# Gate units of 512 columns, issued row block by row block, in a two-layer mixer kernel

## The edit

A pair of gate chunks was eight units (2 chunks x 2 channel blocks x 2 token halves) of 320 columns. It becomes five units of 512 columns: four that take 128 channels by the 512 latent tokens, and one that takes the 128 context tokens as the stationary side against the 512 channels of both chunks. Each row block of a gate pass is a step of its own, and so are the three passes of the branch product. `spread` places side steps by matmul columns and no longer by list entries. Loads, roundings and subtractions count columns over gate units; a gate chunk's delay goes from 2 to 1, and so a subtraction stands right behind its rounding. The first token tile of `merged` is turned by eight transposes into `TP` and rounded from there. The second `tg` buffer moves into `catb`, and `gate_bc` to another part of `work`.

```diff
+TICK = 5120
+        self.seg = (0, KT)
+def columns(s):
+    if not isinstance(s, Step) or s.kind not in ("pass", "ztok", "zfeat", "gate", "bseg", "branch"):
+        return 0
+    u = s.of if s.kind == "pass" else s
+    width = 512 if u.kind in ("gate", "bseg", "branch") else HALF if u.kind == "zfeat" else CW * (1 + u.pi)
+    return (2 if s.kind in ("bseg", "branch") else s.seg[1] - s.seg[0]) * (width + 32)
 def spread(main, side):
-        upto = (i + 1) * len(side) // len(main)
+        done += sum(columns(x) for x in m)
+        upto = done * len(side) // total
...
-        def gates(i, pi, q):
-            c = chunk(l, "w_mgate", i * DM + q * CW, branch=i)
-            return c, [[Step("gate", l=l, n=c.n, blk=b, half=h),
-                        Step("branch", l=l, n=c.n, blk=b, half=h, j=2 * q + b, pi=pi)]
-                       for b in range(2) for h in range(2)]
+        def gates(i, pi):
+            out = []
+            for p in range(2):
+                qs = [2 * p, 2 * p + 1] if n_chunk[0] % 2 == 0 else [2 * p + 1, 2 * p]
+                ca, cb = (chunk(l, "w_mgate", i * DM + q * CW, branch=i) for q in qs)
+                own = lambda c, q, b: (c, [Step("gate", l=l, n=c.n, blk=b), Step("branch", l=l, n=c.n, blk=b, j=2 * q + b, pi=pi)])
+                both = (None, [Step("gate", l=l, n=ca.n, blk=2, c=cb.n), Step("branch", l=l, n=ca.n, blk=2, c=cb.n, j=4 * p, pi=pi)])
+                for k, (c, u) in enumerate([own(ca, qs[0], 0), own(ca, qs[0], 1), both, own(cb, qs[1], 0), own(cb, qs[1], 1)]):
+                    steps = []
+                    for q in range(3):
+                        for kt in range(KT):
+                            steps.append(Step("pass", l=l, n=u[0].n, q=q, of=u[0]))
+                            steps[-1].seg = (kt, kt + 1)
+                    u[0].seg = steps.pop().seg
+                    out += [[("chunk", c, 1, 1)] * (i == 0 and k in (0, 3)) + [s] for i, s in enumerate(steps)]
+                    out += [[u[0]], [Step("bseg", of=u[1], q=0)], [Step("bseg", of=u[1], q=1)], [u[1]]]
+            return out
...
-                    at = passes + delay + int(gap * i)
-                    due += [(at, piece), (at + 1 * (delay > 1), Step("lowpart", of=piece))]
+                    at = passes + (delay + int(gap * i))
+                    due += [(at, piece), (at + (delay > 1), Step("lowpart", of=piece))]
...
-        if e.kind == "pass":
-            passes += 1
-            out += [s for at, s in due if at == passes]
+        of_gate = e.kind in ("gate", "bseg", "branch") or e.kind == "pass" and e.of.kind == "gate"
+        if of_gate or e.kind == "pass":
+            passes += columns(e) / TICK if of_gate else 1
+            out += [s for at, s in due if at <= passes]
...
-        tg = sb("tg", [P, 2, HALF])
+        tg = sb("tg", [P, 512])
+        tgs = [tg[:, :], catb[:, 512:1024]]
...
-                    for kt in range(KT):
+                    for kt in range(*seg):
...
-                        if token and s.pi:
+                        if token and (s.pi or s.kind == "gate"):
                             ins = mm(g[:, :].rearrange("p (c n) -> p c n", c=2), a[:, kt, t], b[:, 0:2, kt, :], start=first, stop=last)
...
+                        if s.blk == 2:
+                            ins = mm(BK[:, :].rearrange("p (c n) -> p c n", c=2), b[:, kt, 0:P], a[:, 0:2, KT + kt, :], start=first, stop=last)
+                        else:
+                            ins = mm(BK[:, :], a[:, w, KT + kt, c], b[:, kt, P:TOK], start=first, stop=last)
...
+                if k == "msplit" and s.t == 0:
+                    tp_free(s)
+                    pe.wait_ge(tg_used, s.before["tg"])
+                    for kt in range(KT):
+                        ins = nc.tensor.transpose(TP[:, kt * P:(kt + 1) * P], merged[:, kt, 0:P], ident)
+                    ins.then_inc(mt_done, 1)
```

More of the change, by code:

```diff
@@ L61, in __init__ @@
         self.what, self.part, self.comps, self.src, self.col, self.branch = what, part, comps, src, col, branch
+        self.seg = (0, KT)
         self.c, self.blk, self.half, self.j, self.pi, self.dest, self.b, self.k, self.q = c, blk, half, j, pi, dest, b, k, q
+def columns(s):
[4 more added lines that the diff above has]
+    return (2 if s.kind in ("bseg", "branch") else s.seg[1] - s.seg[0]) * (width + 32)
 def spread(main, side):
-    out, at = [], 0
-    for i, m in enumerate(main):
+    out, at, done, total = [], 0, 0, sum(columns(x) for m in main for x in m)
+    for m in main:
         out += m
-        upto = (i + 1) * len(side) // len(main)
+        done += sum(columns(x) for x in m)
+        upto = done * len(side) // total
         for s in side[at:upto]:
@@ L210, in make_plan @@
         p2 = [tok("w_in", D_V, "dv"), feat(D_GATE, "gate"), feat(A_GATE, "agate"), feat(A_BG, "bg")]
-        p3 = [gates(0, 0, q) for q in range(4)]
+        p3 = gates(0, 0)
         p4 = wide("w_in", (B_KV, "bkv"), (B_Q, "bq"), 4)
         p4b = [feat(B_GATE, "gate")]
-        p5 = [gates(3, 1, q) for q in range(4)]
+        p5 = gates(3, 1)
         p6 = wide("w_in", (C_K, "ck"), (C_Q, "cq"), 0)
         p6b = [tok("w_in", C_V, "cv"), feat(C_GATE, "gate")]
-        p7 = [gates(1, 2, q) for q in range(4)]
-        p8 = [gates(2, 3, q) for q in range(4)]
+        p7 = gates(1, 2)
+        p8 = gates(2, 3)
         p9 = wide("w_out", (0, ""), (CW, ""), 0) + wide("w_out", (2 * CW, ""), (3 * CW, ""), 4)
@@ L289, in make_plan @@
         body += flat(u[:3]) + spread(u[3:], key_groups(l, "D"))
-        m = units(p2) + units(p3)
+        m = units(p2) + p3
         bg = 15 + 2 * 12
@@ L303, in make_plan @@
             body += [Step("vec", l=l, br="B", t=i, part=p) for i, p in (((t - 2, 1), (t - 1, 0)) if t < NT - 1 else ((2, 1), (3, 0)) if t == NT else ()) if i >= 0]
-        m = units(p4b) + units(p5)
+        m = units(p4b) + p5
         m[0] = [("chunk", p4b[0][0], 1, 1)] + m[0][1:]
@@ L312, in make_plan @@
         body += flat(u[:33])
-        body += spread(u[33:] + units(p7), retention_groups(l))
-        u = units(p8)
+        body += spread(u[33:] + p7, retention_groups(l))
+        u = p8
         u[0] = ysplits("C") + [Step("gate_out", l=l)] + u[0]
         for t in range(NT):
-            u[2 + 7 * t] = u[2 + 7 * t] + [Step("xload", l=l, t=t)]
+            u[14 + 40 * t] = u[14 + 40 * t] + [Step("xload", l=l, t=t)]
         for c in range(2):
[L320 to L323, removed]
+            u[200 + 22 * c] = u[200 + 22 * c] + [Step("gate_in", l=l, c=c)]
+        u[223] = u[223] + [Step("msplit", l=l, t=0)]
+        body += flat(u) + [Step("msplit", l=l, t=1)]
         u = p9
@@ L368, in make_plan @@
                 load = Step("asplit", l=l, c=a, half=kh)
-                due.append((passes + delay + 1, load))
-                due += [(passes + 7 + 1 * i, Step("adav", l=l, c=a, half=kh, part=i, of=load)) for i in range(4)]
-                due += [(passes + 13 + i, Step("adas", l=l, c=a, half=i)) for i in range(2 * kh)]
+                due.append((passes + (delay + 1), load))
+                due += [(passes + (7 + i), Step("adav", l=l, c=a, half=kh, part=i, of=load)) for i in range(4)]
+                due += [(passes + (12 + i), Step("adas", l=l, c=a, half=i)) for i in range(2 * kh)]
             if c.n in nxt:
@@ L397, in number @@
                        "adat", "adav", "adas", "pieces", "raw", "pow", "es", "head", "comb", "cat", "hstat", "ysplit", "msplit", "mod",
-                       "square", "qturn", "kdecay", "ada", "asplit", "vec", "bkd", "kturn", "bturn", "rdec"), 0)
+                       "square", "qturn", "kdecay", "ada", "asplit", "vec", "bkd", "kturn", "bturn", "rdec", "mturn"), 0)
     raw_total = [0] * EARLY
@@ L437, in number @@
             s.pieces = pieces_of[s.n]
-            new = s.j if s.pi and k in ("ztok", "out") else s.n
+            ctx_pair = k == "gate" and s.blk == 2
+            new = s.j if s.pi and k in ("ztok", "out") else s.c if ctx_pair else s.n
             s.pieces = pieces_of[new]
@@ L446, in number @@
                 chunk_used[s.j] = (n["big"], 0)
+            if ctx_pair:
+                chunk_used[s.c] = (n["big"], 0)
             if k == "out":
@@ L462, in number @@
                 s.bk = n["bk"]
-                s.pieces = pieces_of[s.n]
+                s.pieces = pieces_of[s.c if s.blk == 2 else s.n]
                 n["bk"] += 1
-                chunk_used[s.n] = (chunk_used[s.n][0], n["bk"])
+                for c in (s.n, s.c)[:1 + (s.blk == 2)]:
+                    chunk_used[c] = (chunk_used[c][0], n["bk"])
             if k == "branch" and s.pi == 0:
@@ L478, in number @@
                 n["mod"] = n["tg"]
+        if k == "msplit" and s.t == 0:
+            s.tp, s.tp_h, s.tp_k, s.tp_m = n["tp"], n["hturn"], n["kturn"], 0
         if k in ("turn", "pt", "hturn", "rturn") and not (k == "turn" and s.br == "B" and s.what == "q"):
@@ L482, in number @@
             s.tp_k = n["kturn"]
+            s.tp_m = n["mturn"]
```

(93 more changed lines are left out.)

## The computation

```python
gates = jax.nn.sigmoid(h @ p["w_mgate"])              # 1024 -> 4 * 1024
for i, y in enumerate(branches):                      # four branches, 256 wide
    term = gates[..., i*D_MODEL:(i+1)*D_MODEL] * (y @ p["w_branch"][i])
    merged = term if merged is None else merged + term
out = merged @ p["w_out"]
```

## The kernel as it stood

| what | value |
|---|---|
| time, median of 3 | 1351.1 us (1351.06 to 1351.39) |
| profiled execution, first to last instruction | 1349.5 us |
| TensorE matmul busy | 1321.6 us (98%), 9325 matmuls |
| VectorE busy | 890.0 us (66%) |
| ScalarE busy | 563.4 us (42%) |
| chain that ended last | 96% TensorE |
| mean granted TensorE clock | 0.999 of full |

### One profiled run, no edit

One profiled execution on the slowest core, in us unless ns is written; L12 is line 12 of the kernel. 1 busy time (PEld: TensorE's weight loads), 2 busy tenths in 40 slices (PEclk: granted clock), 3 DMA queues, 4 the chain that ended last, 5 costly groups with the idle time before them and its releaser, 6 DMA issues.

```text
span 1349.5 us, 25256 instructions
## 1 busy us (share of the span) xinstructions
PE 1321.6 (98%) x9325; PEld 1248.2 (92%) x9325; DVE 890.0 (66%) x1825; ACT 563.4 (42%) x1256; POOL 78.2 (6%) x99
## 2 busy tenths in 40 slices
PE   5899999999999999999999999999999999999997
PEld 2899999989998999999889999999999999999986
DVE  2687786457665589857875777654766657764355
ACT  1675565234553322223354666532455423223241
POOL 1000000010000001100010000001100000001000
PEclk9999999999999999999999999999999999999999
DMA  9422212122113333365442212122220143214322
GB/s 345 157 64 67 79 40 71 64 73 92 32 33 129 106 111 102 113 176 173 153 148 63 68 40 79 41 63 78 79 71 33 57 146 111 79 40 126 127 77 78
DMA packets 102397, 127.72 MB, mean 95 GB/s; under 512 B 4140, under 2 KB 84744, under 8 KB 102280
## 3 DMA queue, kind: packets, MB, share of 16 engines
q1 hardware_dynamic: 98088, 112.47, 25.6%
q0 software_dynamic: 4192, 13.65, 3.3%
HBM read 119.80 MB, written 6.31 MB: 93 GB/s over the span
## 4 chain that ended last, share of the span: by engine, by line
PE 96%; DVE 1%; issue 1%; DMA 1%; ACT 0%; SPq 0%; POOL 0%; DVEq 0%; ACTq 0%; POOLq 0%
PE G L1615 48%; PE G L1611 15%; PE G L1613 10%; PE BK L1630 8%; PE TO L1731 3%; PE TP L1717 3%; PE S L1708 2%; PE TP L1688 1%; PE S L1710 1%; PE S L1711 1%; PE BK L1645 1%; PE TP L1676 1%; DMA early_raw<-in_w_ada 1%; PE TO L1750 1%; PE S L1664 1%
## 5 line engine op out<-in xcount | busy, mean ns | idle before, releaser
L1615 PE MATMUL G<-h_hi,w_hi 128*128 128x320 f32 x1472 | 249.8, 312 | 0.0
L1615 PE MATMUL G<-h_hi,w_lo 128*128 128x320 f32 x1472 | 248.7, 311 | 0.0
L1615 PE MATMUL G<-h_lo,w_hi 128*128 128x320 f32 x1472 | 246.6, 310 | 0.0
L1228 DVE TENSOR_TENSOR w_lo<-w_raw,w_hi 128x512 fp32r<-128x512 f32 x312 | 205.7, 685 | 49.3 <-ACT w_hi L985 48.8
L1615 PEld LDWEIGHTS G<-h_lo,w_hi 128*128 128x128 f32 x1472 | 222.9, 188 | 0.0
L1615 PEld LDWEIGHTS G<-h_hi,w_hi 128*128 128x128 f32 x1472 | 221.3, 188 | 1.2 <-issue 0.7
L1615 PEld LDWEIGHTS G<-h_hi,w_lo 128*128 128x128 f32 x1472 | 222.0, 188 | 0.0
L985 ACT ACTIVATE w_hi<-w_raw 128x512 fp32r<-128x512 f32 x312 | 181.9, 624 | 54.1 <-DMA w_raw<-in_w_branch 32.4
L1080 ACT ACTIVATE tg<-G 128x320 f32<-128x320 f32 x128 | 55.6, 434 | 214.8 <-PE G L1615 209.2
L1127 ACT ACTIVATE work<-S,neg_max 128x640 f32<-128x640 f32 (+1 forms) x120 | 85.1, 709 | 119.8 <-DVE neg_max L1422 105.9
L1338 DVE SCALAR_TENSOR_TENSOR tg<-tg,BK 128x320 f32<-128x320 f32 x96 | 46.7, 487 | 101.9 <-PE BK L1630 92.3
(11 more groups left out here) (251 smaller groups left out, 1857.4 us busy)
## 6 DMA issues: line engine op xcount, KB each, us to landing
w_raw<-in_w_mgate SPq DMA_DIRECT2D x32, 1024.0 KB, 5.4
w_raw<-in_w_in SPq DMA_DIRECT2D x29, 1024.0 KB, 5.4
w_raw<-in_w_ada SPq DMA_DIRECT2D x17, 1024.0 KB, 5.1
w_raw<-in_w_branch SPq DMA_DIRECT2D x32, 256.0 KB, 5.6
w_raw<-in_w_out SPq DMA_DIRECT2D x8, 1024.0 KB, 5.0
early_raw<-in_w_ada SPq DMA_DIRECT2D x6, 1024.0 KB, 10.6
work<-gate_rows POOLq DMA_DIRECT2D x4, 512.0 KB, 4.9
za<-in_x_prompt POOLq DMA_DIRECT2D x2, 512.0 KB, 8.0
```

The costliest lines, as they stand in the source:

```text
L1228: V.tensor_tensor(w_lo[:, s.n % 2, a:b, :], raw_rows(s), w_hi[:, s.n % 2, a:b, :].bitcast(F32), ALU.subtract).then_inc(lo_done, 1)
L1615: ins = mm(g[:, 0:HALF], a[:, w, kt, c], b[:, kt, half], start=first, stop=last)
```

## A guess before measuring

TensorE was taken to bound the kernel in the changed stages: 1351.1 - 19.5 (fewer matmuls) + 2.3 (transposes) + 1 (VectorE delay) = 1334.9, set at 1333.5 us because transposes should be cheaper; range 1326 to 1345.

## Measured

Run time stayed within half a per cent, up by 0.20%.

The changed kernel takes 1353.6 us (median of 10, 1351.9 to 1356.6) against 1351.2 us for the kernel before beside it: a ratio of 1.0020, 95% interval 1.0012 to 1.0028. It is slower by 0.2%, where 1.3% faster was forecast.

The account below looks back on a forecast made before the run.

Parts of the forecast that it names:

- The attention work that is woven in keeps its matmuls: Attention steps woven among the gate passes: their matmuls stay as they were, so no TensorE time was added for them.
- an allowance of 1 us: VectorE waiting directly behind each rounding may delay attention's reductions; 1 us was added to the sum.
- The count and the pitch: Gate units: 150 matmuls for 240 per two chunks, 226.6 ns for 146.7 apiece, 19.5 us off TensorE over both layers.
- the bound of 2.3: Eight added transposes a layer before the output projection: at most 16 x 0.147 = 2.3 us, by the 320-column pitch.
- The rounding: Weight slots refilled within 13.6 us, formerly free 17.6; five pieces need 3.1 us ScalarE, 3.4 us VectorE, so it holds.
- The rival named: 1,920 single-row-block gate passes each expose 12 ns of TensorE's sequencer: 23 us back, about 1357 us; slower given 0.08.

## Afterwards

### Why the prediction was wrong

**The main cause.** The kernel was forecast at 1333.5 us because 1,440 matmuls fewer save TensorE's fixed cost of about 13 ns each. By the pitch (the distance from one matmul's start to the next) the saving is there: the pitches sum to 18.1 us less. It was taken back by 15.6 us of new stalls (time that TensorE stands between two matmuls beyond their pitch) and 4.8 us of slightly longer pitches. TensorE stalls at steps of attention and retention that now stand where VectorE, or ScalarE, has not yet made their operands: stalls that VectorE released rose from 1.0 to 12.6 us, those that ScalarE released from 4.2 to 7.9. A new order of the list is enough for stalls of this size: given to the kernel with the old 320-column units and unchanged matmuls, it took 1365.7 us against 1351.3 (1363.1 in the execution that was profiled), with stalls of 16.4 us against 5.2. Compared with that kernel the wide units are worth 10 to 12 us; the order spent it, and 2 us more. That the stalls of the changed kernel come from the order in the same way is an inference, since the largest ones stand at other places and the wide units with most of the old order did worse still (1398.4 us).

**The step that failed** was "The attention work that is woven in keeps its matmuls", with an allowance of 1 us, worked out from no row, for VectorE's delay of attention behind the subtractions. In that term's place the trace shows 15.6 us of new stalls, some 11.5 of them released by VectorE. The matmuls stayed; the places did not. A step of attention in TensorE's list waits for VectorE and ScalarE to have done theirs, and everything behind it on TensorE waits too. In the kernel before, its places left 5.2 us of stalls. The change moved all of them and moved VectorE's subtractions as well, and the forecast did not look at what VectorE has to do ahead of each step at its new place. VectorE is 65% busy, but works in order: with 63 us of subtraction left out the changed kernel took 1345.6 us and its stalls fell from 20.8 to 12.5 us, while the same edit in the kernel before gave 1350.8 us against 1351.3. Its mean load was no measure of its lateness.

In the Trainium skill, the page "PSUM — Partial Sum Buffer", section "Engine vs sequencer instructions", says that the queues of ScalarE and VectorE are strictly first in, first out, and that matmuls start in program order. The trace agrees: at 316.1 us five gate matmuls whose operands were ready stood 0.78 us behind a transpose that waited for VectorE.

**The count and the pitch** were right. Where no attention runs, a unit of 30 wide matmuls takes 6.80 us, 226.7 ns apiece, against a forecast of 226.6. Over all gate stages the 1,920 wide matmuls with tokens streaming averaged 228.6 ns; that is some 3.8 of the 4.8 us of longer pitches, a term the sum did not have. What makes those 2 ns was not tried. The sixteen transposes, eight a layer, cost about 1.1 us by the pitch in both layers together, inside the bound of 2.3.

The Trainium skill's page "TensorE: Matmul & The Clock Gate", section "Step-by-step: what each phase is for", gives about 2.5 ns of fixed cost between matmuls that follow each other. This trace shows 13.3 ns at 320 and at 512 columns, with 32-bit operands and new weights for each matmul; the measurement decides. By the page's figure, as an estimate, the 1,440 matmuls would have saved 3.6 us.

**The rounding** has less room, 13.6 us for a weight slot, and that held as argued: TensorE's waits for rounded weights are below 1 us in all. What the forecast priced at 1 us is the other side of the subtraction's place: VectorE idles 79.7 us in front of it, 49.3 before, and attention's operations stand behind. With the gate subtractions put back one count (5,120 columns) behind their roundings the idle time was 52.7 us and the kernel took 1349.9 us, so this accounts for 3 to 4 us.

**The rival named**, a cost at the boundary of each row block, is not what happened. On the old width with single row blocks the median pitch stayed at 147 ns. On the contrary the row blocks are needed: with wide units and whole passes as steps the kernel took 1398 to 1415 us. There 15 places for attention's steps in a pair of chunks, where there were 24, put dependent steps back to back (a wait of 3.08 us between two key transposes), and the granted clock fell to half in and behind such waits, worth an estimated 14 to 21 us of that time.

What stays open is how the stalls divide. The subtraction's place and the sharing-out of attention's steps by columns, each put back in the changed kernel, gave 3 to 4 us and about 2 us. With both put back and the 63 us of subtraction left out, 10.9 us of stalls remained, against 5.2 in the kernel before. The row blocks, the counts of columns for loads and roundings, and the moved buffers were not tried by themselves in wide units.

### What to carry to other kernels

A saving on the busiest engine counts only if the order of everything woven into its list keeps its distances; price a new order by itself, on the old work, before it is given credit for the new. When units get larger, count the places where side work can stand: fewer places put dependent steps next to each other, and finer steps buy them back. A helper engine's mean load says little; read for each step what stands ahead of its operand in that engine's queue.

### What the runs showed of the hardware that was not expected

Added TensorE work was not hidden by the stalls: 80 matmuls more, 18.1 us by the pitch, cost about 13 us even with 20.8 us of stalls in the kernel, since only about 6 us of the stalls closed. And a matmul's width did not change its fixed cost: the median distances in the kernel before, 120, 147 and 227 ns at 256, 320 and 512 columns, lie on one line of 0.417 ns a column and 13.3 ns.

Long waits of TensorE came with a second loss. In the kernel with wide units, whole passes as steps and attention's steps shared out as before, the granted clock fell to 0.50 (1.2 GHz) during a wait of 3.08 us, at 323.0 us, and stayed there to 329.8 us, 5.8 us after the wait had ended.
